# Index scores placed pair by pair between quarters of the projection tiles, with the side work of a tile gathered at one place

**Trace summary.** How to read it: one execution, slowest core, us unless ns; L and a number is a source line. 1 busy time by engine, 2 the same in 40 slices (tenths; PEclk the granted TensorE clock), 3 DMA queues, 4 the chain that set the end, 5 groups by cost and what they waited for, 6 DMA issues and landing times.

```text
span 2559.7 us, 46975 instructions
## 1 busy us (share of the span) xinstructions
PE 2347.5 (92%) x18247; PEld 2174.0 (85%) x18247; DVE 975.3 (38%) x1900; ACT 807.4 (32%) x1543; POOL 852.6 (33%) x651
## 2 busy tenths in 40 slices
PE   4569999999999999997994999999999999997997
PEld 2158888988999998987994887999999999986997
DVE  5442346555311223443116333777512122353113
ACT  0022233333333333332222223445333333332221
POOL 5032222323333333333442322333433333342441
PEclk6679999999999999998997999999999999997999
DMA  8955556565333332323441554233333333222443
GB/s 290 341 169 161 152 152 198 174 182 163 93 91 90 86 85 77 78 66 103 131 125 44 159 153 122 75 81 83 94 89 94 88 84 80 76 74 79 128 130 136
DMA packets 442877, 312.07 MB, mean 122 GB/s; under 512 B 21304, under 2 KB 413376, under 8 KB 441480
## 3 DMA queue, kind: packets, MB, share of 16 engines
q1 hardware_dynamic: 415064, 283.35, 37.6%
q10 hardware_dynamic: 27632, 26.21, 3.3%
HBM read 280.81 MB, written 30.92 MB: 122 GB/s over the span
## 4 chain that ended last, share of the span: by engine, by line
PE 69%; issue 16%; POOL 5%; DVE 4%; DMA 3%; DVEq 1%; ACT 1%; ACTq 0%; SPq 0%; POOLq 0%
PE proj L606 20%; PE proj L608 20%; PE proj L612 19%; POOL w_lo L501 4%; PE misc L803 2%; PE misc L776 2%; DMA rel_windows<-rel_rows 1%; PE proj L654 1%; PE misc L785 1%; DMA work<-in_w_ada 1%; PE misc L734 1%; DVE act_lo L1273 1%; PE proj L624 1%; PE misc L668 1%; PE misc L568 1%
## 5 line engine op out<-in xcount | busy, mean ns | idle before, releaser
L606 PE MATMUL proj<-act_hi,w_hi 128*128 128x288 f32 (+1 forms) x4672 | 1343.2, 302 | 66.7 <-issue 34.8
L608 PE MATMUL proj<-act_lo,w_hi 128*128 128x288 f32 (+1 forms) x4672 | 1320.3, 298 | 0.0
L501 POOL TENSOR_TENSOR w_lo<-raw,w_hi 128x512 fp32r<-128x512 f32 (+1 forms) x584 | 761.7, 1306 | 1475.3 <-ACT w_hi L975 1475.3
L612 PE MATMUL proj<-act_hi,w_lo 128*128 128x288 f32 (+1 forms) x4672 | 1004.0, 296 | 0.0
L606 PEld LDWEIGHTS proj<-act_hi,w_hi 128*128 128x128 f32 (+1 forms) x4672 | 887.3, 190 | 110.3 <-issue 95.8
L608 PEld LDWEIGHTS proj<-act_lo,w_hi 128*128 128x128 f32 (+1 forms) x4672 | 888.5, 190 | 2.1
L612 PEld LDWEIGHTS proj<-act_hi,w_lo 128*128 128x128 f32 (+1 forms) x4672 | 758.1, 190 | 0.0
L975 ACT ACTIVATE w_hi<-raw 128x512 fp32r<-128x512 f32 (+1 forms) x584 | 364.4, 629 | 1178.5 <-PE proj L612 1160.5
L1276 DVE SCALAR_TENSOR_TENSOR acc<-work,kw_tok,acc 128x256 f32<-128x256 f32 (+3 forms) x128 | 72.8, 600 | 129.8 <-ACT work L1040 123.7
L1276 DVE SCALAR_TENSOR_TENSOR xy<-misc,hg,xy 128x512 f32<-128x512 f32 (+1 forms) x32 | 16.6, 517 | 241.7 <-PE misc L803 241.3
L494 POOL TENSOR_TENSOR act_lo<-xy,act_hi 128x576 fp32r<-128x576 f32 x32 | 51.6, 1624 | 166.0 <-ACT act_hi L984 116.9
(11 more groups left out here) (192 smaller groups left out, 1737.1 us busy)
## 6 DMA issues: line engine op xcount, KB each, us to landing
raw<-in_w_in SPq DMA_DIRECT2D x448, 256.0 KB, 2.9
xy<-in_w_ada SPq DMA_DIRECT2D x64, 1024.0 KB, 7.6
work<-in_w_ada SPq DMA_DIRECT2D x32, 1024.0 KB, 9.7
raw<-in_w_out SPq DMA_DIRECT2D x128, 256.0 KB, 2.8
x_keep<-xy ACTq DMA_DIRECT2D x32, 288.0 KB, 2.5
lb<-x_keep SPq DMA_DIRECT2D x24, 288.0 KB, 3.2
x_keep<-xy ACTq DMA_DIRECT2D x4, 1152.0 KB, 13.5
out_y_prompt<-work SPq DMA_DIRECT2D x4, 1024.0 KB, 4.1
```

What stands on the lines that cost most here:

```text
L501: pool.tensor_tensor(w_lo[:, c, :, 0:width], raw[:, c, :, 0:width], w_hi[:, c, :, 0:width].bitcast(F32), ALU.subtract)\
L606: pe.matmul(dst, w_hi[:, c, kk, 0:width], act_hi[:, k, cols], start=(k == 0), stop=False)
L608: pe.matmul(dst, w_hi[:, c, kk, 0:width], act_lo[:, k, cols], start=False, stop=False)
L612: m = pe.matmul(proj[b][0:width, half, 0:HALF], w_lo[:, c, kk, 0:width], act_hi[:, k, cols], start=False, stop=(k == KT - 1))
```

**Starting point.**

| what | value |
|---|---|
| median of 3 runs | 2563.92 us |
| the profiled execution, its own time | 2561.74 us |
| its span | 2559.7 us |
| PE matmul busy | 2347.5 us (92%) |
| DVE, ACT, POOL busy | 975.3, 807.4, 852.6 us |
| chain that ended last, PE's share | 69% (issue 16%) |
| PE idle before L668 (index scores), until ACT's relu L1040 | 9.7 us, 16 times |
| PE idle before L624 (`w_ada` pieces), until the DMA | 19.3 us, 12 times, longest 2.6 us |
| DMA over the whole span | 122 GB/s |

**Task.**

```python
def modulate(x, c, g, w_ada, b_ada):
    mod = jnp.dot(jax.nn.silu(c), w_ada) + b_ada
    shift, scale, gate = jnp.split(mod, 3, axis=-1)
    h = rmsnorm(x, g) * (1 + scale[:, None]) + shift[:, None]
    return h, gate[:, None]
...
    xa, za, qb, kb, vb, zb, qc, kc, vc, zc, qi, ki, wi = project(h, w_i)
...
    qi = rope_partial(split_heads(qi, N_IDX_HEADS), pos)
    ki = rope_partial(ki[:, :, None], pos)[:, :, 0]
...
def dsa_attend(q, qi, w, k, v, ki, q_pos, k_pos, topk):
    sc = jnp.einsum('thd,sd->ths', qi, ki).astype(jnp.float32) * IDX_DIM ** -0.5
    score = jnp.einsum('ths,th->ts', jax.nn.relu(sc), w.astype(jnp.float32))
```

**Modification.** Scores are issued a pair (two heads of one block of keys) at a time: block 1 behind the third quarter of a tile, block 2 behind the fourth, blocks 3 and 4 behind the first and second quarter of the next tile. Both units of a `w_ada` piece, the turn of the last piece's rows and the swap product stand together behind the second quarter. The orders on ACT and DVE follow; on DVE the take of the piece's rows now comes at the start of a step and no longer holds the bank after the rotation.

```diff
-                def late(i, u, b):
-
-                    if u == 1 and 0 < i <= LATE[l]:
+                def late(i, b):
+
+                    if i < LATE[l]:
+                        late_unit(i, 0, b)
+                        late_unit(i, 1, b)
+                    if 0 < i <= LATE[l]:
                         late_turn(i - 1, b)
-                    if i < LATE[l]:
-                        late_unit(i, u, b)
...
                 def query_tile(q, b, use, first=False):
 
-                    chunks(QI + q, b, use, (0, 1))
+                    chunks(QI + q, b, use, (0,))
+                    if not first:
+                        score(q - 2, 3, q == 2)
+                    chunks(QI + q, b, use, (1,))
+                    if not first:
+                        score(q - 2, 4, q == 2)
+                    late(q, b)
+                    hold(pe, late_read, LATE_AT[l] + q + l)
                     swap(QI - 1 + q, 1 - b, swap_i[:, :], qi_raw, P)
-                    late(q, 0, b)
                     chunks(QI + q, b, use, (2,))
-                    late(q, 1, b)
-                    chunks(QI + q, b, use, (3,))
                     if first:
                         hold(pe, ki_ready, l + 1)
                         hold(pe, t_read, l * T_EV + 2)
-                    scores(q - 1, first)
+                    score(q - 1, 1, first)
+                    chunks(QI + q, b, use, (3,))
+                    score(q - 1, 2, first)
...
-                    chunks(LRU + 2 * g, 1, g + 4, (0,))
-                    if not first:
-                        gates(g - 1)
-                    chunks(LRU + 2 * g, 1, g + 4, (1,))
...
-                    late(AT + 2 * g, 0, 1)
-                    chunks(LRU + 2 * g, 1, g + 4, (2,))
-                    late(AT + 2 * g, 1, 1)
-                    chunks(LRU + 2 * g, 1, g + 4, (3,))
...
+                    chunks(LRU + 2 * g, 1, g + 4, (0,))
+                    gates(g - 1)
+                    chunks(LRU + 2 * g, 1, g + 4, (1,))
+                    late(AT + 2 * g, 1)
+                    chunks(LRU + 2 * g, 1, g + 4, (2, 3))
                     chunks(LRU + 1 + 2 * g, 0, g + 5, (0, 1))
-                    late(AT + 1 + 2 * g, 0, 0)
-                    chunks(LRU + 1 + 2 * g, 0, g + 5, (2,))
-                    late(AT + 1 + 2 * g, 1, 0)
-                    chunks(LRU + 1 + 2 * g, 0, g + 5, (3,))
+                    late(AT + 1 + 2 * g, 0)
+                    chunks(LRU + 1 + 2 * g, 0, g + 5, (2, 3))
...
                 def query_tile(q, b, first=False):
-                    upper(QI + 1 + q, range(4))
+                    upper(QI + 1 + q, (0,))
+                    if not first:
+                        relus(q - 2, 3, q == 2)
+                    upper(QI + 1 + q, (1,))
+                    if not first:
+                        relus(q - 2, 4, q == 2)
+                    upper(QI + 1 + q, (2,))
+                    relus(q - 1, 1, first)
+                    upper(QI + 1 + q, (3,))
                     take_query(q, b)
-                    relus(q - 1, first)
+                    relus(q - 1, 2, first)
...
+                for q in range(8):
+                    take_rows(q, (q + 1) % 2)
+                    if q > 0:
+                        add_scores(q - 1, 3)
+                        add_scores(q - 1, 4)
+                    query(q, (q + 1) % 2, q == 0)
+                    add_scores(q, 1)
+                    add_scores(q, 2)
```

More of the change, by code:

```diff
@@ L660, in t_event, with score @@
                     hold(pe, t_read, l * T_EV + e)
-                def scores(q, first=False):
+                def score(q, b, first=False):
                     hold(pe, roped, l * 17 + q + 2)
-                    for e, (b, hh) in enumerate((b, hh) for b in (1, 2, 3, 4) for hh in range(2)):
+                    for hh in range(2):
+                        e = 2 * (b - 1) + hh
                         hold(pe, idx_read, l * 64 + (8 * q + e - 3 if not first or e > 3 else 0))
@@ L697, in _ @@
                 m.then_inc(t_made, 1)
[L698 to L701, removed]
+                late(0, 1)
+                chunks(QI, 1, 0, (2, 3))
                 hold(pe, roped, l * 17 + 1)
@@ L742, in recurrent_block @@
                         hold(pe, late_read, LATE_AT[l] + AT + l + 1)
-                    chunks(LRU + 2 * g, 1, g + 4, (0,))
-                    if not first:
-                        gates(g - 1)
-                    chunks(LRU + 2 * g, 1, g + 4, (1,))
                     if first:
-                        swap(QI + 7, 0, swap_i[:, :], qi_raw, P)
-                    late(AT + 2 * g, 0, 1)
-                    chunks(LRU + 2 * g, 1, g + 4, (2,))
-                    late(AT + 2 * g, 1, 1)
-                    chunks(LRU + 2 * g, 1, g + 4, (3,))
-                    if first:
-                        scores(7)
+                        chunks(LRU, 1, 4, (0,))
+                        score(6, 3)
+                        chunks(LRU, 1, 4, (1,))
+                        score(6, 4)
+                        late(AT, 1)
+                        hold(pe, late_read, LATE_AT[l] + AT + l)
+                        swap(QI + 7, 0, swap_i[:, :], qi_raw, P)
+                        chunks(LRU, 1, 4, (2,))
+                        score(7, 1)
+                        chunks(LRU, 1, 4, (3,))
+                        score(7, 2)
+                        chunks(LRU + 1, 0, 5, (0,))
+                        score(7, 3)
+                        chunks(LRU + 1, 0, 5, (1,))
+                        score(7, 4)
+                        late(AT + 1, 0)
+                        chunks(LRU + 1, 0, 5, (2, 3))
+                        return
+                    if g == 1:
                         hold(pe, idx_read, (l + 1) * 64)
                         t_event(2)
+                        if LATE[l] == AT:
+                            hold(pe, late_read, LATE_AT[l] + AT + l + 1)
+                    chunks(LRU + 2 * g, 1, g + 4, (0,))
[3 more added lines that the diff above has]
+                    chunks(LRU + 2 * g, 1, g + 4, (2, 3))
                     chunks(LRU + 1 + 2 * g, 0, g + 5, (0, 1))
-                    late(AT + 1 + 2 * g, 0, 0)
-                    chunks(LRU + 1 + 2 * g, 0, g + 5, (2,))
-                    late(AT + 1 + 2 * g, 1, 0)
-                    chunks(LRU + 1 + 2 * g, 0, g + 5, (3,))
+                    late(AT + 1 + 2 * g, 0)
+                    chunks(LRU + 1 + 2 * g, 0, g + 5, (2, 3))
                 recurrent_block(0, True)
@@ L855, in _ @@
                         if h == 0 and s == 1:
-                            late(3 * AT, 1, t % 2)
+                            late(3 * AT, t % 2)
                         if h < 8:
@@ L1033, in _, with relus @@
                 take_query(0, 1)
-                def relus(q, first=False):
-                    for e, (b, hh) in enumerate((b, hh) for b in (1, 2, 3, 4) for hh in range(2)):
+                def relus(q, b, first=False):
+                    for hh in range(2):
+                        e = 2 * (b - 1) + hh
                         hold(act, idx_made, l * 64 + 8 * q + e + 1)
@@ L1093, in recurrent_block @@
                 def recurrent_block(g, first=False):
-                    upper(LRU + 1 + 2 * g, (0, 1))
-                    if not first:
-                        gates(g - 1)
[L1097 to L1102, removed]
+                    if first:
+                        upper(LRU + 1, (0,))
+                        relus(6, 3)
+                        upper(LRU + 1, (1,))
+                        relus(6, 4)
+                        upper(LRU + 1, (2,))
+                        relus(7, 1)
+                        upper(LRU + 1, (3,))
+                        take_input(0)
+                        relus(7, 2)
+                        upper(LRU + 2, (0,))
+                        relus(7, 3)
+                        upper(LRU + 2, (1,))
+                        relus(7, 4)
+                        upper(LRU + 2, (2, 3))
+                    else:
+                        upper(LRU + 1 + 2 * g, (0, 1))
+                        gates(g - 1)
+                        upper(LRU + 1 + 2 * g, (2, 3))
+                        take_input(g)
+                        upper(LRU + 2 + 2 * g, (0, 1))
                         square_states(g - 1)
-                    upper(LRU + 2 + 2 * g, (2, 3))
+                        upper(LRU + 2 + 2 * g, (2, 3))
                     take_gate_path(LRU + 1 + 2 * g, 0, g)
@@ L1467, in _, with rotate @@
                 dve.memset(acc[:, :], 0.0)
-                def rotate(n, raw_parts, rot, b, kept=False):
+                def rotate(n, raw_parts, rot, b):
                     hold(dve, swapped, l * 17 + n + 1)
@@ L1473, in rotate @@
                     tt(halves(rot), wide(proj[b])[0:rows], halves(rope[0:rows, 1, :]), ALU.mult)
-                    if not kept:
-                        dve.drain().then_inc(bank_free[b], 1)
+                    dve.drain().then_inc(bank_free[b], 1)
```

(16 more changed lines are left out.)

**Predicted.** The prediction took TensorE to bound the tiles that the change touches. From 2564 us it took off 11 for the scores and added 42 and 22 for waits, 2617 us, stated as 2615 us, range 2586 to 2645.

**Effect.** New time over old: 1.0333, so slower.

The changed kernel takes 2652.07 us (median of 4 runs, 2651.28 to 2654.39) against 2564.82 us of the kernel before in the same comparison: ratio 1.0333, 95% interval 1.0312 to 1.0354. It is 87 us slower. The profiled execution took 2651.98 us, its span is 2649.9 us, 90 us more than before.

A forecast was written before the change was run, and what follows sets the result against it.

The forecast's parts named there:

- The waits in the query tiles: Query tiles: unit 1 reached about 10 us after the last quarter's end, landing at 11.4 to 11.9; 22 us over 15 tiles.
- The waits in layer 0's recurrent tiles: Layer 0's recurrent tiles: TensorE waits about 2.5 us more for unit 1; 2.5 to 3 us on each of 15, 42 us.
- The clock behind the waits: Recurrent tiles: a quarter after a wait took 4.7 us instead of some 3.2; longer waits should keep or repeat this.
- The gain of the score pairs: Query tiles: score pairs among the quarters and one switch fewer save some 0.7 us a tile, 11 us over 16 tiles.
- The sum: Whole kernel: 2564 - 11 + 42 + 22 = 2617 us, taken as 2615 us.
- The strongest way to the other side: Unit 1 lands within about 6 us of issue, adding no wait; only the 11 us gain is left, 2553 us.

**Why the prediction was right in its direction and wrong in its size.**

The main cause of the measured outcome: unit 1, the second half of each 2 MB piece of `w_ada`, is used one quarter of a tile earlier while its load is issued when it always was. TensorE waits for it, 53.6 us more over the kernel, and its granted clock falls around these waits, which costs another 41.5 us. With unit 1 alone put back behind the third quarter the changed kernel took 2571.17 us instead of 2652.07; with the loads issued half a tile earlier and TensorE's order left as changed it took 2541.27 us.

The forecast was slower, 2615 us with a range of 2586 to 2645; the measured 2652.07 us lies 7 us above the range. Its steps:

- *The waits in the query tiles* (unit 1 reached about 10 us behind a quarter's end, landed after 11.4 to 11.9 us, a wait of 1.2 to 1.7 us, 22 us in sum): right in mechanism and sum. The waits there rose from 4.4 to 28.6 us, +24.2, and in the tile looked at closely unit 1 was usable 11.7 us behind the first score product after the quarter. The landing of 8.2 to 8.7 us that the step needs was picked from a spread of 5.4 to 9.3 us without a reason; it measured 8.5 us in that tile. The closeness of the sum is in part luck: most tiles waited 0.9 to 1.4 us, and five near the start of the two layers made up for it with 2.2 to 4.5 us each.
- *The waits in layer 0's recurrent tiles* (42 us, of which 2.5 us of waiting on each of 15 tiles is 37.5): the mechanism was right and the waiting somewhat too high. It rose from 14.9 to 44.2 us, +29.4, that is 2.0 us a tile. All waits for pieces together rose by 53.6 us, where 59.5 were forecast.
- *The clock behind the waits*: this is the step that failed. The prediction saw one slow stretch, a quarter that took 4.7 us instead of 3.2 after a wait of 1.88 us, and said that longer waits "should keep or repeat" it, but gave it at most 0.5 us in a recurrent tile (2.5 to 3 us against 2.5 of waiting, 4.5 us in all) and nothing in the query tiles. It cost 41.5 us: the time at 1.2 GHz rose from 251 to 334 us. The trace of the kernel before could have warned: three of its eight waits in these tiles had such a slow quarter behind them, each some 1.5 us longer. The gathered units make, in seven of the fifteen recurrent tiles, two waits, of 1.6 to 3.4 and of 1.2 to 2.0 us, with only some 1 us of small products between them; in all seven the clock fell, for 7 to 10 us each time. Of the eight tiles with one wait (0.9 to 3.1 us) it fell in two. With products that nothing reads in place of most of the waits the clock rose from 0.937 to 0.951 or more and the time fell by 34 us.
- *The gain of the score pairs* (0.7 us a query tile, 11 us): the tile did become shorter, 20.55 to 20.00 us where nothing waits, 0.55 us. But it was not carried to the end: with unit 1 put back the kernel was still 6 us slower than before (ratio 1.0031, 1.0010 to 1.0051), and a new wait of 7.4 us stands in it before the first gate products of the two layers, because the last scores end later and VectorE's top-k search and convolution with them. That takes back most of the relu wait of 9.7 us that the pairs save, and some 8 us go to the clock. In the changed kernel the gate wait is 5.6 us. The prediction followed the scores on TensorE and did not ask who needs the last of them.
- *The sum* (2617 us): against the terms as measured, 37 us are missing for the clock and some 7 us for the gain that did not arrive, and the waits for pieces were put 6 us too high; together some 38 us, and the sum was 35 us too low.
- *The strongest way to the other side* (unit 1 lands within about 6 us of its issue): did not occur; unit 1 was usable 9.6 us after its issue in a recurrent tile of the changed kernel. What made the waits go was to issue the pair earlier, 18 us before its use: they fell from 72.9 to 6.3 us.

**What to carry to other kernels.**

When a consumer is moved forward, read when its data is issued and how long it takes to land, and move the issue as well: here that turned a loss of 87 us into a gain of 24 us, with TensorE's order the same. (How much of these 24 us the earlier loads would give without the new order was not run.) Price a wait on TensorE by what runs behind it too: here 54 us of waits cost another 42 us through the lower clock, and a short burst of small products between two waits did not keep the clock up. And when the last of a set of products is spread out, follow the engine that needs the last one.

**What the runs showed of the hardware that was not expected.**

The granted clock fell in the second of two short waits, with work between them: in the recurrent tile looked at closely TensorE was idle 3.41 us, did 32 products of 128x128 with two columns of weights in 1.06 us, was idle 1.92 us, and was at 0.50 before it went on. It fell around the two waits in all seven recurrent tiles that have two: in one of them already in the first wait, of 2.25 us, in another only behind the second. Of the eight tiles with a single wait it fell in two, behind 2.41 and 3.08 us, and not behind one of 2.43 us. What decides between these is not shown. Filling the idle time of that tile with 88-column products held the clock at 1.00. That filling is not cheap: one fp32 product of 128x88 held TensorE for 0.23 us, and 418 of them 96 us.
